# Two-layer hybrid decoder step: moved weight loads, reordered squares, rotated banks and a finer last tile

## What was changed

`wv`: the first two loads of the value weights wait for all of output "a" and for the last turned tile of `XT`, where before they waited for all but the last half tile of output "a". `woa`: part 0 is loaded in step 1, parts 1 and 2 in step 2, and part k in step k from 3 on; before, part k-1 in step k and two parts in step 15. ScalarE's `step_last` squares both halves ahead of the logarithm of the first. The banks of output "b" are shifted by one in the second pass. In the last tile of output "b" in the second pass, the second half is multiplied, added and counted into the statistics in two parts of 256 columns, and the first half's statistics are taken in two parts of 256 also.

```diff
--- before.py
+++ after.py
@@ -448,7 +448,16 @@
                 ti = TILES[p][n]
                 rows = tile_rows(ti)
                 tt = TB[p] + n
-                k = (2 * n + nh + 1 - p) % 5 if ab == "a" else 5 + (2 * n + nh) % 3
+                k = (2 * n + nh + 1 - p) % 5 if ab == "a" else 5 + (2 * n + nh + p) % 3
+                if ab == "b" and p == 1 and n == NT[1] - 1 and nh == 1:
+                    for half in range(2):
+                        kh = 5 + (k - 5 + half) % 3
+                        take(kh, "vres", 2 * (2 * TB[p] + NT[p] + n) + 2 + half)
+                        for e in range(16):
+                            c = (e % 4) * 512 + half * 256
+                            ins = mm(bank(kh, 256, rows), ot_rows(ti, e), WBIG[:, 4 + e // 4, c:c + 256], e == 0, e == 15)
+                        ins.then_inc(S["pob"], 1)
+                    return
                 if e0 == 0:
                     take(k, "vres", 2 * (2 * TB[p] + (0 if ab == "a" else NT[p]) + n) + nh + 1)
                 for e in range(e0, e1):
@@ -903,9 +912,9 @@
                 if rec_s:
                     ske(si)
                 sq(U)
+                sq(U + 1)
                 rln(U)
                 rex(U)
-                sq(U + 1)
                 rln(U + 1)
                 rex(U + 1)
                 if is_sample(p, H - 2):
@@ -1139,8 +1148,22 @@
                 rows = tile_rows(ti)
                 r = res_index(p, ab, n)
                 c = slice(nh * 512, (nh + 1) * 512)
-                k = (2 * n + nh + 1 - p) % 5 if ab == "a" else 5 + (2 * n + nh) % 3
+                k = (2 * n + nh + 1 - p) % 5 if ab == "a" else 5 + (2 * n + nh + p) % 3
                 src = XIN[n % 4] if ab == "a" else X1[ti]
+                if ab == "b" and p == 1 and n == NT[1] - 1:
+                    st = STT[ln_index(p, ab, n) % 4]
+                    if nh == 0:
+                        v.scalar_tensor_tensor(out=X1[ti][0:rows, c], in0=src[0:rows, c], scalar=ALPHA, in1=bank(k, 512, rows), op0=ALU.mult,
+                                               op1=ALU.add)._wait_ge(S["pob"], 2 * (TB[p] + n) + 1).then_inc(S["vres"], 1)
+                    for half in range(2):
+                        ch = slice(nh * 512 + half * 256, nh * 512 + half * 256 + 256)
+                        if nh == 1:
+                            v.scalar_tensor_tensor(out=X1[ti][0:rows, ch], in0=src[0:rows, ch], scalar=ALPHA, in1=bank(5 + (k - 5 + half) % 3, 256, rows),
+                                                   op0=ALU.mult, op1=ALU.add)._wait_ge(S["pob"], 2 * (TB[p] + n) + 2 + half).then_inc(S["vres"], 1)
+                        i = 2 * nh + half
+                        v.bn_stats(out=st[0:rows, i * 6:(i + 1) * 6], in_=X1[ti][0:rows, ch])._wait_ge(
+                            S["vres"], 2 * r + (2 + half if nh else 1)).then_inc(S["vstt"], 1)
+                    return
                 v.scalar_tensor_tensor(out=X1[ti][0:rows, c], in0=src[0:rows, c], scalar=ALPHA, in1=bank(k, 512, rows), op0=ALU.mult,
                                        op1=ALU.add)._wait_ge(S["po" + ab], 2 * (TB[p] + n) + nh + 1).then_inc(S["vres"], 1)
                 x = ln_index(p, ab, n)
@@ -1152,7 +1175,9 @@
                 r = res_index(p, ab, n)
                 x = ln_index(p, ab, n)
                 st = STT[x % 4]
-                v.bn_aggr(out=st[0:rows, 24:26], in_=st[0:rows, 0:12])._wait_ge(S["vstt"], 2 * r + 2).then_inc(S["vag"], 1)
+                quarters = ab == "b" and p == 1 and n == NT[1] - 1
+                v.bn_aggr(out=st[0:rows, 24:26], in_=st[0:rows, 0:24 if quarters else 12])._wait_ge(
+                    S["vstt"], 2 * r + (4 if quarters else 2)).then_inc(S["vag"], 1)
                 X = X1[ti][0:rows, :]
                 v.scalar_tensor_tensor(out=X, in0=X, scalar=st[0:rows, 24:25], in1=LNG[0:rows, :], op0=ALU.subtract, op1=ALU.mult)._wait_ge(
                     S["vag"], x + 1).then_inc(S["vn1"], 1)
@@ -1592,9 +1617,8 @@
                     store_state(p, k - 2, 1)
                 if p == 1 and k == 1:
                     g.wait_ge(S["pob"], 2 * NT[0])
-                load_part(woa, (k - 1) // 2, 64 * ((k - 1) % 2))
-                if k == H - 1:
-                    load_part(woa, 7, 64)
+                for i in ((1, 2) if k == 2 else (k if k > 2 else 0,)):
+                    load_part(woa, i // 2, 64 * (i % 2))
                 if is_sample(p, k - 3):
                     snormed(p, k - 3)
                 if p == 0 and k == 9:
@@ -1659,7 +1683,8 @@
                 for k in range(1, H):
                     step(p, k)
                 step_last(p)
-                g.wait_ge(S["poa"], 2 * (TB[p] + NT[p]) - 1)
+                g.wait_ge(S["poa"], 2 * (TB[p] + NT[p]))
+                g.wait_ge(S["d_xt", 7], 16 * (2 * p + 1))
                 load_big(wv, 0)
                 load_big(wv, 1)
                 last = 1
@@ -1669,8 +1694,6 @@
                         load_wuz(gr + 4)
                     gates(p, gr, blk, False)
                     if blk == last:
-                        if gr == 1:
-                            g.wait_ge(S["poa"], 2 * (TB[p] + NT[p]))
                         if 1 <= gr < 6:
                             load_big(wv, gr + 1)
                         if gr == 5:
```

## The computation

```python
def hgrn2_branch(x, s0, w_in, lb, gnorm, w_out):
    q, f_logit, i_in, gate = jnp.split(x @ w_in, 4, axis=-1)
    ...
    o, s_new = hgrn2_recurrence(q, log_f, v, s0)
    o = o * lax.rsqrt(jnp.mean(jnp.square(o), axis=-1, keepdims=True) + LN_EPS)
    o = o * gnorm.astype(jnp.float32).reshape(N_HEADS_A, HEAD_V)
    o = o.reshape(bsz, seq_len, E_A).astype(x.dtype) * jax.nn.silu(gate)
    return o @ w_out, s_new.astype(s0.dtype)

def chunk_gmlp_branch(x, w_in, lnv_g, lnv_b, w_s, b_s, w_out):
    proj = x @ w_in
    u, v = jnp.split(jax.nn.gelu(proj[..., :2 * E_B]), 2, axis=-1)
    z = proj[..., 2 * E_B:]
    v = layer_norm(v, lnv_g, lnv_b)
    ...
    out = u * mixed * jax.nn.silu(z)
    return out @ w_out, v
```

## Where the time went without the edit

| | before |
|---|---|
| time, median of 3 runs | 1243.63 us (1232.68 to 1425.09) |
| profiled execution's own time | 1236.58 us |
| its span on the slowest core (core 6) | 1235.5 us |
| spans of the 8 cores | 1222.2 to 1235.5 us |
| mean granted clock of TensorE, core 6 | 0.996 |
| PE busy (matmul) | 1195.9 us, 97% |
| PE weight load busy | 656.5 us, 53% |
| VectorE, ScalarE, GpSimd busy | 846.0, 733.9, 649.0 us |
| DMA, mean over the span | 127 GB/s |

### Profiler output for the unedited kernel

One profiled execution on the slowest core, in us unless ns is written; L12 is line 12 of the kernel. 1 busy time (PEld: TensorE's weight loads), 2 busy tenths in 40 slices (PEclk: granted clock), 3 DMA queues, 4 the chain that ended last, 5 costly groups with the idle time before them and its releaser, 6 DMA issues.

```text
span 1235.5 us, 25041 instructions; the slowest of 8 cores (1222.2 to 1235.5 us)
## 1 busy us (share of the span) xinstructions
PE 1195.9 (97%) x8880; PEld 656.5 (53%) x8880; DVE 846.0 (68%) x1474; ACT 733.9 (59%) x1404; POOL 649.0 (53%) x789
## 2 busy tenths in 40 slices
PE   4999999999899999999999999999999999999997
PEld 2656665666444445444465666666644444554443
DVE  3488887777595268636577777877769515875487
ACT  3679888888423366531368888888842435763300
POOL 5276676677512546662036677667760255567500
PEclk9999999999999999999999999999999999999999
DMA  9387877877948930399446777888685694008512
GB/s 209 52 149 146 166 150 148 171 161 131 209 143 103 166 71 2 59 152 182 119 112 140 142 160 132 169 171 184 149 177 131 115 160 79 1 1 133 107 68 77
DMA packets 103784, 157.39 MB, mean 127 GB/s; under 512 B 66544, under 2 KB 68592, under 8 KB 103664
## 3 DMA queue, kind: packets, MB, share of 16 engines
q0 software_dynamic: 27504, 95.58, 42.6%
q1 hardware_dynamic: 76160, 60.21, 21.2%
HBM read 192.73 MB, written 27.00 MB: 178 GB/s over the span
## 4 chain that ended last, share of the span: by engine, by line
PE 81%; DMA 7%; DVE 5%; ACT 2%; issue 2%; POOL 2%; SPq 0%; DVEq 0%; ACTq 0%; POOLq 0%
PE PS L305 81%; DMA ARENA<-xp 2%; DMA ARENA<-ARENA 2%; DMA XT<-ARENA 1%; DVE ARENA L1147 1%; DVE ARENA L1144 1%; DVE ARENA L1157 1%; ACT L685 1%; POOL ARENA L1478 1%; DMA WH<-wia 1%; DMA ARENA<-s 1%; DMA WBIG<-woa 1%; ACT ARENA L761 0%; DVE ARENA L1032 0%; DVE ARENA L1160 0%
## 5 line engine op out<-in xcount | busy, mean ns | idle before, releaser
L305 PE MATMUL PS<-XT,WH 128*128 128x512 bf16 x2560 | 588.9, 380 | 5.9 <-ACT ARENA L815 2.2
L305 PEld LDWEIGHTS PS<-XT,WH 128*128 128x128 bf16 x2560 | 243.1, 98 | 275.9 <-issue 12.0
L305 PE MATMUL PS<-WBIG,OT 128*128 128x512 bf16 x1024 | 228.2, 381 | 4.6 <-DMA WBIG<-woa 2.3
L305 PEld LDWEIGHTS PS<-WBIG,OT 128*128 128x128 bf16 x1024 | 99.1, 98 | 123.2 <-issue 8.6
L685 ACT ACT_TABLE_LOAD x108 | 138.6, 1283 | 2.9 <-PEq L141 1.1
L1167 DVE SCALAR_TENSOR_TENSOR ARENA<-ARENA,PS 128x512 f32<-128x512 f32 (+1 forms) x80 | 46.6, 591 | 128.8 <-ACT ARENA L816 128.8
L305 PE MATMUL PS<-WH,XT 128*128 128x128 bf16 x2048 | 129.7, 219 | 0.6 <-issue 0.6
L305 PEld LDWEIGHTS PS<-WH,XT 128*128 128x128 bf16 x2048 | 119.6, 98 | 4.8 <-issue 0.7
L1478 POOL TENSOR_TENSOR ARENA<-ARENA,GB 128x512 bf16<-128x512 f32 (+1 forms) x68 | 86.6, 1302 | 66.0 <-DVE ARENA L1194 66.0
L305 PE MATMUL PS<-WBIG,XT 128*128 128x512 bf16 x512 | 112.8, 379 | 0.0
L1429 POOL TENSOR_TENSOR ARENA<-ARENA 128x4 f32<-128x4 f32 x64 | 39.2, 613 | 134.2 <-DVE ARENA L1032 134.2
(11 more groups left out here) (163 smaller groups left out, 1897.6 us busy)
## 6 DMA issues: line engine op xcount, KB each, us to landing
WH<-wia POOLq DMA_DIRECT2D x64, 512.0 KB, 8.9
ARENA<-s SPq DMA_DIRECT2D x32, 512.0 KB, 6.2
sso<-ARENA POOLq DMA_DIRECT2D x32, 512.0 KB, 5.9
WH<-wuz POOLq DMA_DIRECT2D x32, 512.0 KB, 9.2
ARENA<-xp SPq DMA_DIRECT2D x24, 512.0 KB, 6.1
WBIG<-woa POOLq DMA_DIRECT2D x32, 256.0 KB, 5.3
WBIG<-wv POOLq DMA_DIRECT2D x16, 512.0 KB, 12.0
WBIG<-wob POOLq DMA_DIRECT2D x16, 512.0 KB, 8.5
```

Of the source, the lines that this page charges most:

```text
L305: return pe.matmul(out, lhsT=lhsT, rhs=rhs, start=start, stop=stop, skip_group_check=True)
```

## Expected

TensorE was taken as the bound, busy 1195.9 of 1235.5 us. Gains of 2.3 + 2.3 + 2.2 + 1.6 + 0.5 = 8.9 us, counted as 7.5, from 1240 us and rounded down gave 1231 us, range 1222 to 1241 us.

## Timing with the edit

Run time stayed within half a per cent, down by 0.35%.

| | before | after |
|---|---|---|
| time, median of 21 runs | 1235.75 us | 1231.61 us |
| ratio to the kernel before | | 0.9965, 95% interval 0.9955 to 0.9975 |
| profiled execution's own time | 1236.58 us | 1235.13 us |
| spans of the 8 cores | 1222.2 to 1235.5 us | 1222.7 to 1234.1 us |
| PE weight loads | 8880 | 8896 |

The kernel became faster by 0.35% of 1235.75 us, which is 4.3 us (3.1 to 5.6 us by the interval). Some executions of every kernel are longer because one or both groups of four cores, 0 to 3 and 4 to 7, show a lower granted clock throughout; the medians contain them, the ratios leave them out, and where the profiled execution was such a one, with the load changes alone, only cores 0 to 3 are read.

What follows compares the result with a forecast made beforehand.

Steps and rivals of the forecast that it cites:

- the centre: Whole kernel: the expected time of 1231 us, from 1240 less a gain of 7.5 us, rounded down.
- The bank wait: Second pass, first bank of output "b": its reader finished an item earlier, so TensorE's wait goes, 1.6 us.
- The tail: Behind the last matmul: final add and statistics over 256 columns instead of 512 save about 0.5 us.
- The squares: Last head, once in each pass: second sum of squares no longer waits for ScalarE's logarithm and exponential, 2.3 us.
- The loads: Last output part lands before TensorE asks, 2.3 us; value weights avoid the transposing DMA, so gates come sooner, 2.2 us.
- The forecast's worst case: Removed waits reappear, TensorE waits 2.3 us for the next head's weights, 16 weight loads show 1.6 us: 1247.5 us.
- A deduction of 1.4 us: Whole kernel: some of the 8.9 us summed turns into the next wait, so 7.5 us was counted.

## Afterwards

### Why the centre was right, and two of its steps were not

**The main cause of the measured gain.** The change made the kernel 4.3 us faster (ratio 0.9965, interval 0.9955 to 0.9975), and it did so by three small stretches that became shorter on every core alike: 1.77 us because the first bank of output "b" in the second pass is one that VectorE has already read, 1.32 us because in the last head of the first pass both squares run ahead of the logarithm, and 0.44 us because the last tile ends in quarters. That is 3.53 us. With the banks alone put back, the stretch from TensorE's wait for the mixed rows of the second pass to the end grew from 116.77 to 118.54 us on the median core; the 0.44 us are what this kernel, with old banks and quartered last tile, is still shorter there than the kernel before (118.98 us). With the squares alone put back, the last head of the first pass, from its first square to the first residual, grew from 8.84 to 10.16 us on all 8 cores. The kernel with these parts alone and the old loads had a ratio of 0.9966 (0.9952 to 0.9980), and the kernel with the load changes alone 0.9998 (0.9988 to 1.0008). The 0.8 us between 3.53 and 4.3 us lie within the interval; the load changes may hold some of it, and I can't say how much.

**The bank wait, forecast 1.6 us: right, 1.77 us.** The step was that a bank whose reader has finished earlier takes this wait away. Before, TensorE's first matmul of output "b" in the second pass stood behind VectorE's read of the last gate's bank. Before and after, TensorE's timeline on cores 6 and 5 (start, us, instruction, idle before it and what ended it), first before:

```profile
1156.96 7.07 PE L305 MATMUL PS<-XT,WH 128*128 128x512 bf16 x32
1165.64 14.62 PE L305 MATMUL PS<-WBIG,OT 128*128 128x512 bf16 x67 [1.61 <-DVE ARENA L1167]
```

and after:

```profile
1157.69 7.07 PE L305 MATMUL PS<-XT,WH 128*128 128x512 bf16 x32
1164.59 15.70 PE L305 MATMUL PS<-WBIG,OT 128*128 128x512 bf16 x72
```

From the start of the last pair of gate matmuls to the first of output "b" it was 1165.64 - 1156.96 = 8.68 us and is now 1164.59 - 1157.69 = 6.90 us, with no wait put in its place.

**The tail, forecast 0.5 us: right, 0.44 us.** The step was that the last add and statistics over 256 columns instead of 512 leave the tail shorter by about half, less a fixed part of each instruction. Halving the columns didn't halve the instructions: 0.70 us became 0.43 and 0.71 became 0.44, and the aggregate over twice as many statistics grew from 0.22 to 0.27 us. The Trainium skill says the same in "VectorE: DVE Perf Modes", section "The TRN2 errata": SBUF-source operations pay a fixed extra latency per instruction, so a smaller operand gains less than its share. The statistics are such an operation, and their 0.71 and 0.44 us agree. The durations give 0.27 + 0.27 - 0.05 = 0.49 us and the stretch became 0.44 us shorter, so the 16 additional weight loads of 98 ns each, 1.6 us in all, cost at most some hundredths of a microsecond.

**The squares, forecast 2.3 us in two passes: mis-sized, 1.32 + 0.03 us.** The step "the second sum of squares no longer waits for ScalarE" held in both passes, but "once in each pass: 2.3 us" took a wait that vanishes for time that is gained. In the first pass nothing stood close behind it. TensorE on core 6, before (start, us, instruction, idle before it and what ended it):

```profile
332.14 1.03 PE L305 MATMUL PS<-WBIG,OT 128*128 128x512 bf16 x4
334.32 0.38 PE L305 MATMUL PS<-ARENA,onesB 128*128 128x512 bf16 x1 [1.16 <-ACT ARENA L761]
```

and after, where the same step takes 332.05 - 331.19 = 0.86 us instead of 334.32 - 332.14 = 2.18:

```profile
331.19 1.03 PE L305 MATMUL PS<-WBIG,OT 128*128 128x512 bf16 x4
332.05 0.38 PE L305 MATMUL PS<-ARENA,onesB 128*128 128x512 bf16 x1
```

In the second pass GpSimd did. There the last-but-one head is a sample head, and GpSimd multiplies its state (3.77 us) and issues two stores (1.18 us) ahead of the product that finishes the last head's rows. Counted from TensorE's restart behind its wait for the state update of the head before, that product started after 919.25 - 908.42 = 10.83 us, and in the kernel before after 918.50 - 907.66 = 10.84 us: the earlier square didn't move it. So TensorE stopped 0.57 us for the product, and then 0.98 us instead of 0.43 for the residual's bank. When the two stores were issued behind the product, the last head of the second pass fell from 9.31 to 8.15 us. TensorE on core 5 of the changed kernel (start, us, instruction, idle before it and what ended it):

```profile
918.42 1.68 PE L305 MATMUL PS<-WBIG,OT 128*128 128x512 bf16 x7
920.67 1.24 PE L305 MATMUL PS<-WBIG,OT 128*128 128x512 bf16 x5 [0.57 <-POOL OT L1461]
922.89 3.40 PE L305 MATMUL PS<-WBIG,OT 128*128 128x512 bf16 x15 [0.98 <-DVE ARENA L1167]
```

and on core 6 before, where the 12 matmuls run without a stop behind the wait for ScalarE (counted as above, the next item starts after 922.16 - 907.66 = 14.50 us here and after 922.89 - 908.42 = 14.47 us in the changed kernel):

```profile
917.87 0.38 PE L305 MATMUL PS<-ARENA,onesB 128*128 128x512 bf16 x1 [1.16 <-ACT ARENA L761]
...
918.97 2.75 PE L305 MATMUL PS<-WBIG,OT 128*128 128x512 bf16 x12
922.16 4.04 PE L305 MATMUL PS<-WBIG,OT 128*128 128x512 bf16 x18 [0.43 <-DVE ARENA L1144]
```

**The loads, forecast 2.3 + 2.2 = 4.5 us: wrong, about nothing.** This was the step that failed most: that the last output part would land in time (2.3 us), and that value weights kept out of the way of the transposing DMA would free the gates (2.2 us). Both happened, as with the new loads neither wait came on any core, but the kernel with these two changes alone had a ratio of 0.9998. Four things were overlooked.

First, both waits were read on the one slowest core, which was the slowest in part because of them. The wait for the last output part came on 2 of 8 cores before, and on 6 of 16 if the kernel with the old loads and all other parts of the change is counted in; "the 16 cores with the old loads" are these two executions. The wait for turned rows or first gates, in the first pass, came on 5 of those 16 cores and was 0.57 us in the mean over them.

Second, the wait for the last output part hid another, and its length isn't its cost. Core 6 before, PE (start, us, instruction, idle before it and what ended it):

```profile
317.75 0.39 PE L305 MATMUL PS<-ARENA 128*128 128x128 bf16 x4
...
321.35 0.59 PE L305 MATMUL PS<-WBIG,OT 128*128 128x512 bf16 x2 [2.34 <-DMA WBIG<-woa]
...
323.33 2.95 PE L305 MATMUL PS<-WBIG,OT 128*128 128x512 bf16 x8
326.11 0.39 PE L305 MATMUL PS<-ARENA 128*128 128x128 bf16 x4
```

Core 6 after, the same matmuls:

```profile
319.97 0.39 PE L305 MATMUL PS<-ARENA 128*128 128x128 bf16 x4
...
322.59 0.22 PE L305 MATMUL PS<-identB,ARENA 128*64 128x128 bf16 x1 [0.94 <-DVE ARENA L1068]
...
323.44 1.89 PE L305 MATMUL PS<-WBIG,OT 128*128 128x512 bf16 x8
325.16 0.39 PE L305 MATMUL PS<-ARENA 128*128 128x128 bf16 x4
```

The 0.94 us for VectorE's sample keys were already there on every core that hadn't waited for the load, so of the 2.34 us only 1.40 were additional, and a load wait shorter than 0.9 us cost nothing. But behind the 2.34 us TensorE's granted clock fell: between 322.03 and 325.50 us it was 0.51 of full speed (the level of 1.2 GHz), and eight matmuls took 2.95 us that take 1.89 at full clock. From the first to the last line the stretch took 8.36 us on this core and takes 5.19 after, 3.17 us less. Among the 16 cores with the old loads two others were longer than 5.2 us in it, 5.66 and 6.08 us, which makes 0.28 us in the mean over the 16; with the new loads it is 5.19 to 5.21 us on every core. The clock fell in the same way behind the longest wait for turned rows, 3.05 us on core 4 before: to 0.50 for 3.4 us, which by the same measure is about 1.7 us more on this core (an estimate), 0.1 us in the mean.

Third, holding the value weights back moved the collision. They are now in flight when the fifth group of u and z weights is loaded. DMA issues of core 6 between 364 and 412 us (KB each, median us to landing), before:

```profile
WH<-wuz POOLq DMA_DIRECT2D x4, 512.0 KB, 8.9
```

and after:

```profile
WH<-wuz POOLq DMA_DIRECT2D x4, 512.0 KB, 12.3
```

The turning is fast: the slowest turned tile of a core landed after 6.3 to 15.5 us in the 16 cores with the old loads and after 3.5 to 4.5 us in 36 cores with the new ones (four kernels with 8 cores each and 4 cores of a fifth), and the step of 14.96 us that the chain of waits had before no longer occurs. But the u and z weights need 12.3 us instead of 8.9, and TensorE waits for them:

```profile
384.64 18.73 PE L305 MATMUL PS<-XT,WH 128*128 128x512 bf16 x86
404.55 7.71 PE L305 MATMUL PS<-XT,WH 128*128 128x512 bf16 x35 [1.19 <-DMA WH<-wuz]
```

In all kernels with the new loads this wait came in the first pass on 15 of 36 cores, 14.66 us in all or 0.41 us in the mean; in 16 cores with the old ones it never came in that pass.

Fourth, the second output part in step 2 made TensorE wait. The forecast's worst case had it wait for the next head's weights; it was the turned keys of the second pass instead. TensorE on core 2 of the changed kernel, 9 us behind the issue of that part:

```profile
661.62 1.67 PE L305 MATMUL PS<-XT,WH 128*128 128x512 bf16 x7
664.34 0.38 PE L305 MATMUL PS<-ARENA 128*128 128x128 bf16 x4 [1.05 <-DMA ARENA<-ARENA]
```

In this step the first of the two transposes landed after 2.4 us (median) in the 16 cores with one part and after 4.8 us in the 36 cores with two. TensorE waited for the keys on none of the 16 and on 16 of the 36, up to 1.99 us, 0.30 us in the mean.

So 0.28 + 0.57 + 0.1 = 0.95 us were removed and 0.41 + 0.30 = 0.71 us put in their place, in the mean over the cores. The difference of 0.2 us is what a ratio of 0.9998 is worth. Why the transposes suffered was not tested apart. Their queue and GpSimd's are both given as shares of the same 16 engines (45.0% and 37.9% on core 6 before, between 364 and 412 us), and they were slow where more weight loads were in flight, in both places. The Trainium skill, in "DMA: Bandwidth & Descriptors", section "Queues, rings and completion order", says that each engine goes round-robin between its queue rows at packet granularity; the longer landings of both sides agree with such sharing, though no run here shows the packets.

**The total.** I forecast 1231 us and the median is 1231.6. That is luck, as errors cancelled: the start was taken as 1240 us from three runs, where 21 runs gave 1235.75, the gain as 7.5 us, where it is 4.3, and another 1.5 us were taken off by rounding down. A deduction of 1.4 us for waits that reappear was right in kind and much too small: of the 8.9 us summed, 5.3 didn't come on every core as gains.

### What to carry to other kernels

The length of a wait in the table isn't what its removal brings. It can be next to nothing: 1.16 us in the last head of the second pass brought 0.03. It can be somewhat more: 1.16 us in the first pass brought 1.32, and 1.61 us at the bank brought 1.77. And behind a long wait the granted clock can fall, so that 2.34 us cost 3.17. Look for what else the waiting engine needs next, and when that would be ready if the first wait were gone, and compare the stretch with that of a core that didn't wait. In a kernel on several cores, read each wait on every core; one that has the same length on all of them can be counted on, up to the next wait behind it; one that comes and goes with DMA traffic is worth about the mean of what it costs, less what the moved transfer collides with next. In-order queues of helper engines want the product that the critical engine waits for ahead of stores that nobody waits for.

### What the hardware showed that I hadn't expected

- Issuing a DMA costs GpSimd's queue time that stands in the way of its computing: the two stores of the sample state took 1.18 us, about 0.59 us each, and moving them behind the product shortened TensorE's path by 1.16 us. The Trainium skill's "DMA: Bandwidth & Descriptors", section "Anatomy of one DMA", puts sequencer dispatch at about 50 ns and calls descriptor generation small; for the whole of an issue of 512 KB as GpSimd's row shows it, the measurement here is larger and decides.
- Stretches in which no engine waits for a DMA mostly repeat to 0.02 us on all 8 cores (8.84 or 8.85 us in the first pass of the changed kernel), so an effect of 0.03 us could be told from one of 1.32 us in a single execution each, where the ratio of whole times has an interval of 1.2 to 1.7 us either way for the kernels with 8 and 12 runs.
- TensorE's granted clock fell to half (1.2 GHz) for 3.4 us right behind single waits of 1.66 to 4.59 us, for a DMA or for GpSimd, among matmuls at full clock. On core 6 before, the fall behind a wait of 2.34 us made this stretch 1.8 us longer than the wait alone did. Not every such wait had it: behind 2.73 us for turned keys, on core 5 of the kernel with the stores moved, the clock stayed at full speed.
- The same 256 KB load of the last output part made TensorE wait 2.34 us on one core, 1.29 us on another and not at all on the six others of the same execution, with identical programs.
